# Moving the transposes of the residual next to the router matmuls that read them

**Profile.** How to read it: one execution, slowest core, us unless ns; L and a number is a source line. 1 busy time by engine, 2 the same in 40 slices (tenths; PEclk the granted TensorE clock), 3 DMA queues, 4 the chain that set the end, 5 groups by cost and what they waited for, 6 DMA issues and landing times.

```text
span 1855.5 us, 25121 instructions
## 1 busy us (share of the span) xinstructions
PE 1810.7 (98%) x8997; PEld 1504.2 (81%) x8997; DVE 1409.3 (76%) x1027; ACT 1177.7 (63%) x936; POOL 351.1 (19%) x327
## 2 busy tenths in 40 slices
PE   7999999999999999999999999999999999999997
PEld 6888888678889878888888888888888888888776
DVE  4576676553334788889889889899889888988964
ACT  4655565342232577777777777777777777777764
POOL 5223324530000502111111111111211211111000
PEclk9999999999999999999999999999999999999999
DMA  6434443343346299999999999999999999999941
GB/s 184 117 101 103 114 129 101 106 142 85 97 132 265 83 388 363 366 379 367 364 377 363 373 373 376 370 371 377 369 368 382 368 363 378 369 364 378 356 151 46
DMA packets 152888, 503.71 MB, mean 271 GB/s; under 512 B 15290, under 2 KB 75362, under 8 KB 119204
## 3 DMA queue, kind: packets, MB, share of 16 engines
q1 hardware_dynamic: 140916, 478.10, 69.5%
q0 software_dynamic: 11872, 24.83, 5.6%
q10 hardware_dynamic: 48, 0.07, 0.0%
HBM read 493.28 MB, written 25.90 MB: 280 GB/s over the span
## 4 chain that ended last, share of the span: by engine, by line
PE 84%; DVE 4%; POOL 4%; ACT 4%; issue 3%; DMA 1%; SPq 0%; POOLq 0%; DVEq 0%; ACTq 0%
PE gu_ps L2088 24%; PE dn_ps L2103 13%; PE gu_ps L2092 12%; PE gu_ps L1856 7%; PE gu_ps L1858 7%; PE gu_ps L1857 7%; PE dn_ps L2109 6%; PE et_ps L2074 3%; PE gu_ps L2256 1%; PE gu_ps L2079 1%; ACT w_hi L894 1%; PE gu_ps L1878 1%; POOL win L797 1%; POOL dx L783 1%; POOL slot_rows L822 1%
## 5 line engine op out<-in xcount | busy, mean ns | idle before, releaser
L1677 DVE TENSOR_TENSOR split_l<-ring,split_h 128x2048 fp32r<-128x2048 f32 x384 | 868.2, 2288 | 111.5 <-ACT split_h L1160 108.6
L1160 ACT ACTIVATE split_h<-ring 128x2048 fp32r<-128x2048 f32 x384 | 727.7, 1916 | 164.6 <-PE gu_ps L2092 123.9
L2088 PE MATMUL gu_ps<-split_h,xgT_h 128*128 128x512 f32 x992 | 274.8, 399 | 0.0
L2092 PE MATMUL gu_ps<-split_l,xgT_h 128*128 128x512 f32 x992 | 265.5, 389 | 0.0
L2088 PE MATMUL gu_ps<-split_h,xgT_l 128*128 128x512 f32 x992 | 265.4, 389 | 0.0
L2088 PEld LDWEIGHTS gu_ps<-split_h,xgT_l 128*128 128x128 f32 x992 | 186.2, 188 | 39.4
L2092 PEld LDWEIGHTS gu_ps<-split_l,xgT_h 128*128 128x128 f32 x992 | 186.2, 188 | 39.1
L2088 PEld LDWEIGHTS gu_ps<-split_h,xgT_h 128*128 128x128 f32 x992 | 184.1, 188 | 38.8
L1337 DVE TENSOR_TENSOR w_lo<-w_raw,w_hi 128x2048 fp32r<-128x2048 f32 (+1 forms) x45 | 102.8, 2285 | 142.7 <-ACT w_hi L894 130.1
L810 POOL COPY icur<-slots 128x1 int32 (+1 forms) x31 | 53.0, 1711 | 691.9 <-PE et_ps L2074 691.9
L2103 PE MATMUL dn_ps<-split_h,actT_h 128*128 128x512 f32 x512 | 161.2, 396 | 4.7 <-issue 4.7
(11 more groups left out here) (339 smaller groups left out, 2601.0 us busy)
## 6 DMA issues: line engine op xcount, KB each, us to landing
ring<-in_w_gate_up SPq DMA_DIRECT2D x256, 1024.0 KB, 7.2
ring<-in_w_down SPq DMA_DIRECT2D x128, 1024.0 KB, 8.2
w_raw<-in_w_in SPq DMA_DIRECT2D x28, 1024.0 KB, 5.8
arow<-acum_rows POOLq DMA_DIRECT2D x16, 512.0 KB, 6.4
w_raw<-in_w_ssd_out SPq DMA_DIRECT2D x8, 1024.0 KB, 5.8
w_raw<-in_w_in SPq DMA_DIRECT2D x9, 512.0 KB, 6.6
w_raw<-in_w_mix_out SPq DMA_DIRECT2D x4, 1024.0 KB, 8.7
wpg<-in_w_ple_gate SPq DMA_DIRECT2D x2, 2048.0 KB, 20.6
```

What stands on the lines that cost most here:

```text
L1160: a.activation(split_h[s % SPLIT][:, :], ring[s % RING][:, :], ACT.Copy).then_inc(hi_done, 1)
L1677: v.tensor_tensor(split_l[s % SPLIT][:, :], ring[s % RING][:, :], split_h[s % SPLIT][:, :].bitcast(F32), ALU.subtract).then_inc(lo_done, 1)
L2088: t.matmul(gu_ps[:, b * 512:b * 512 + 512], x[:, k, :], split_h[s][:, b * 512:b * 512 + 512], start=False, stop=False)
L2092: o = t.matmul(gu_ps[:, b * 512:b * 512 + 512], xgT_h[:, k, :], split_l[s][:, b * 512:b * 512 + 512], start=False, stop=k == KD - 1)
```

**Old kernel.**

- median of 3 runs: 1859.56 us (1857.28 to 1859.96)
- the profiled execution, its own time: 1857.28 us
- its span: 1855.5 us
- TensorE matmul, busy: 1810.7 us (98%)
- VectorE busy: 1409.3 us (76%)
- ScalarE busy: 1177.7 us (63%)
- GpSimd busy: 351.1 us (19%)
- granted clock of TensorE, mean: 0.997
- chain that ended last: PE 84%, DVE 4%, POOL 4%, ACT 4%, issue 3%, DMA 1%

**Reference program.**

```python
x = x + (g_ssd * y_ssd + g_pool * y_pool) @ w_mix_out[i]
h = rms_norm(x, ffn_norm_g[i])
...
logits = (hf @ w_router + b_router).astype(jnp.float32)
top_val, top_idx = lax.top_k(logits, TOP_K)
weights = jax.nn.softmax(top_val, axis=-1)
...
gu = xb @ w_gate_up[e] + b_gate_up[e]          # per expert, on the rows routed to it
...
y = act @ w_down[e] + b_down[e]
```

**Patch.** On TensorE, the transposes of chunk c-1 are no longer issued inside `mix_out`; for chunks 0, 1 and 2 they are issued directly ahead of that chunk's `logits`. Both tiles of chunks 1 and 2 now run without a break, and `logits(0)` and `logits(1)` come after the second tile of the following chunk instead of after its first. In ScalarE's order the copies of chunk c-1 come after `square(c)` and `root(c)` instead of ahead of them. The tail, from the second tile of chunk 3, stays as it is.

```diff
--- before.py
+++ after.py
@@ -1127,12 +1127,11 @@
                 a.activation(wx[:, c, :], wx[:, c, :], ACT.Exp).then_inc(route_exp, 1)
 
             for c in range(CH - 1):
+                square(c)
+                root(c)
                 if c:
                     for h in range(2):
                         turned_x1(c - 1, h)
-                square(c)
-                root(c)
-                if c:
                     weigh(c - 1)
             for h in range(2):
                 turned_x1(CH - 2, h)
@@ -2003,9 +2002,6 @@
                 ts = slice(c * P, c * P + P)
                 for h in halves:
                     for i in range(2):
-                        if c and h == 0 and i == 1:
-                            turned_x1(c - 1, 0)
-                            turned_x1(c - 1, 1)
                         if c == CH - 1 and h == 1 and i == 1:
                             rank(2)
                             turned_x1(c, 0)
@@ -2044,12 +2040,21 @@
             pe.sem_inc(et_free, 1)
             pe.sem_inc(chunk_used, CHUNKS)
             mix_out(0)
-            for c in range(1, CH):
-                mix_out(c, (0,))
-                logits(c - 1)
-                if c > 1:
-                    rank(c - 2)
-                mix_out(c, (1,))
+            mix_out(1)
+            for h in range(2):
+                turned_x1(0, h)
+            logits(0)
+            mix_out(2)
+            for h in range(2):
+                turned_x1(1, h)
+            logits(1)
+            rank(0)
+            mix_out(3, (0,))
+            for h in range(2):
+                turned_x1(2, h)
+            logits(2)
+            rank(1)
+            mix_out(3, (1,))
             pe.wait_ge(sid_done, CH - 1)
             first_rows((0,), range(4))
             turned_x1(3, 1)
```

**Predicted.** TensorE was taken to bound the touched stretch, 576 to 618 us; stalls of 2.1, 3.3 and 0.4 us lose 5.8, about 1 is slack, so 1859.6 + 4.7 = 1864.3 us. Predicted: 1864.0 us, between 1860.0 and 1867.5.

**After the run.** Slower: a run takes 0.62% more time than it did.

| | before | after |
|---|---|---|
| median, us | 1859.76 (1857.28 to 1863.26, 4 runs) | 1871.39 (1870.95 to 1872.67, 4 runs) |
| ratio after / before | | 1.0062, 95% interval 1.0050 to 1.0075 |
| profiled execution, its own time / its span, us | 1857.28 / 1855.5 | 1876.94 / 1875.2 |
| TensorE matmul busy, us | 1810.7 | 1821.8 |
| mean granted clock of TensorE | 0.997 | 0.990 |

The change makes the kernel slower by 11.6 us. The number of instructions is the same, 25121, and so are TensorE's 8997 matmuls; yet its busy time grew by 11 us. That is the first hint: matmuls took longer, not only waits.

The account below looks back on a forecast made before the run.

Parts of the forecast that it names:

- TensorE would wait, where, and how long: Router matmuls on TensorE wait for ScalarE's copies: stalls of about 2.1, 3.3 and, for chunk 2, 0.4 us.
- TensorE loses 5.8 us: In the stretch the change touches, TensorE's stalls for ScalarE's copies cost it 5.8 us.
- the 4.7 us of the prediction: Part of TensorE's loss that reaches the last residual, then passes on serially to the kernel's end: 4.7 us.
- about 1 us of slack absorbs part of it: At the last projection, VectorE adds 0.8 us after TensorE could hand over; about 1 us of the loss is slack.
- the first scatters would still start near 618 us: GpSimd's first scatters keep their start near 618 us despite the change.
- the last four scatters wait for the last indices: On GpSimd, the last four of 16 scatters wait for the last routing indices and move by 4 to 5 us.
- the delay passes through scatters, slot table and weight loads to the end: Behind the last residual the path is serial to the expert weights; 4.7 us pass on, the expert loop returns nothing.
- The rival, that unbroken tiles hide the stalls and the scatters stay the limit at their own pace: Unbroken projection tiles and removed VectorE waits hide stalls; weight loads start as today, 1859 us; chance of same 0.26.

**Why the prediction had the direction and missed the size.**

The main cause of the 11.6 us: TensorE is idle for 2.15 and 3.53 us, waiting for copies that now stand behind a square and a root in ScalarE's queue, and with each of the two waits its granted clock falls to 0.50 for about 6.8 us. The waits cost 6.1 us with the third, short one; the half clock cost about 6.0 us more. Together that is 12.1 us, and TensorE ended the last projection 12.1 us late. Of this 0.8 us was slack: VectorE's last addition to the residual, called the last residual here, came 11.3 us late (636.60 against 625.26 us).

- **That TensorE would wait, where, and how long: right.** The prediction took ScalarE's chain (square, mean, root, first copy) from the trace and said 2.1, 3.3 and 0.4 us. Measured were 2.15, 3.53 and 0.40 us. Two of its differences are loose: 4.05 less 0.87 us is 3.2, not 3.3, and 5.8 less 1 us of slack is 4.8, not 4.7; its sum gives 1864.3 us and its last line says 1864.0. The second wait was longer than 3.2 us because the square of chunk 2 began 1.07 us behind the start of VectorE's addition and not 0.78 us as before.
- **That "TensorE loses 5.8 us": this step failed.** It priced the idle time and let all matmuls behind it run at the speed of the trace before. There the clock was 1.00 from 592 to 640 us and TensorE's longest wait was 0.94 us; the change puts waits of 2.15 and 3.53 us in its place. With the waits kept and filled with matmuls that nobody reads, the clock stayed at 1.00 and the kernel took 1865.24 us; the changed kernel, measured beside it, took 1871.73 us, and the kernel before 1860.03 us. So 6.5 us of the loss are the clock, and 5.2 us are what the waits alone cost. That is 0.5 us from the 4.7 us of the prediction. The Trainium skill, "TensorE: Matmul & The Clock Gate", Part 1: The HAM clock gate, says that the gate sets the clock by how busy the array has been recently and knows two levels, 1.2 and 2.4 GHz. The trace agrees: 1.00 and 0.50, with the four falls of the two traces of the changed kernel between 0.5 us before and 1.1 us behind the end of the idle stretch. By that rule the clock belonged in the sum, as a term or at least as a case with a chance of its own, once the change opened waits of 2 to 3.5 us in a busy TensorE.
- **That about 1 us of slack absorbs part of it: nearly right.** Before the change the last residual began 0.8 us behind the end of TensorE's last projection, held up by VectorE's own work; after it 0.03 us. The projection ended 12.1 us late and the residual began 11.3 us late, so 0.8 us was absorbed.
- **That the first scatters would still start near 618 us: wrong in the changed kernel.** They started at 624.46 us, since the half clock delays the router matmuls of chunk 1 too; with the waits filled they started at 619.99 us. It made no difference: in a second trace of the changed kernel GpSimd was idle for 5.86 us behind the first four.
- **That the last four scatters wait for the last indices: only nearly so.** Before the change they began straight behind the twelfth scatter, at GpSimd's own pace, and less than 0.3 us later than the last indices would have let them; so it was in the second trace of the changed kernel too. In the first trace they did wait, 4.41 us. The second indices, on which the eight scatters before them depend, came 12.7 us late, the last indices 12.6 us, and the last four scatters began 12.65 us late (all in the second trace). Either delay alone would have moved them about as far.
- **That the delay passes through scatters, slot table and weight loads to the end: right.** In the second trace of the changed kernel the last residual came 12.8 us late and the weight loads were issued 12.6 us late (657.77 against 645.13 us). Of this 1.3 us was there already ahead of the touched stretch; that leaves 11.4 us, and the medians differ by 11.7 us.
- **The rival, that unbroken tiles hide the stalls and the scatters stay the limit at their own pace: fell for this change.** The scatters did run at their own pace before, but they had to wait for the later second indices. Unbroken tiles are harmless but give nothing: with TensorE's order changed and ScalarE's left as it was, the kernel took 1859.62 us against 1860.03 us, ratio 1.0003 (0.9993 to 1.0012).

The range ended at 1867.5 us. The waits alone (1865.24 us) fall inside it; the clock was outside every case that it covered.

**What to carry to other kernels.**

When a change makes a busy TensorE wait for some us, price the wait twice: its length, and the matmuls behind it at half clock, which here cost about 3 us for each of the two long waits, the one of 2.15 as well as the one of 3.53 us. The wait of 0.40 us brought no such cost, and the next part shows longer ones that did not either, so the second price is a case with a chance and not a certainty. When two engines' orders are changed together, look at the consumer's queue: what stands ahead of the copy decides the wait, and here putting ScalarE's copies back in front of one square and one root removed all of the loss that could be measured (1859.62 against 1860.03 us). To tell a wait's cost from the clock's, fill the wait with matmuls that nobody reads and compare.

**What the runs showed of the hardware that was not expected.**

The length of an idle stretch alone did not decide whether the clock fell. A wait of 2.15 us came with a fall to 0.50 in both traces of the changed kernel. At the start of the second expert, TensorE waits for VectorE in every kernel: 2.83 us before the change and 3.13 us with ScalarE's order put back, and the clock stayed at 1.00 in both; 3.10 us with the waits filled, 3.34 and 2.95 us in the two traces of the changed kernel, and it fell in all three. TensorE's timeline there, before the change and with ScalarE's order put back:

```profile
665.33 1.03 PE L2079 MATMUL gu_ps<-bparts,sel 96*128 96x512 bf16 x4 [2.83 <-DVE xgT_l L1683]
```

```profile
666.05 1.03 PE L2085 MATMUL gu_ps<-bparts,sel 96*128 96x512 bf16 x4 [3.13 <-DVE xgT_l L1683]
```

With the waits filled, and then in the first and the second trace of the changed kernel:

```profile
670.99 1.88 PE L2092 MATMUL gu_ps<-bparts,sel 96*128 96x512 bf16 x4 [3.10 <-DVE xgT_l L1682]
```

```profile
681.46 1.89 PE L2084 MATMUL gu_ps<-bparts,sel 96*128 96x512 bf16 x4 [3.34 <-DVE xgT_l L1682]
```

```profile
678.08 1.03 PE L2084 MATMUL gu_ps<-bparts,sel 96*128 96x512 bf16 x4 [2.95 <-DVE xgT_l L1682]
```

Behind waits of 3.13 and 3.10 us the same four matmuls span 1.03 us in one kernel and 1.88 us in the other. In the last row they still run at 1.00; there the clock falls 1.4 us behind the start of the row. Up to the next transposes such a fall cost 1.6 us in the filled kernel and in the second trace (7.9 and 8.0 us instead of 6.3) and 2.8 us in the first (9.2 us). It is therefore one possible source of differences of about 2 us between executions; how often it comes, and whether it comes more often in the changed kernel, was not measured.

The other surprise is in the first trace of the changed kernel alone. There VectorE's scaling of the last chunk's logits was held up for 2.9 us although the router matmuls had ended, and TensorE then waited 3.8 us:

```profile
644.86 0.25 DVE L1601 SCALAR_TENSOR_TENSOR lg<-dn_ps,rstd,brt 128x32 f32<-128x32 f32 x1 [2.92 <-remote]
```

ScalarE's last copy of transposes, ahead of it, had begun 2.1 us behind the start of its transposes, against 0.6 us in the second trace. The two delays make up the 4.4 us that this trace lost there. What held them is open. They were absent in the second trace, and a profiled execution that lies 5 us over its kernel's median should not be read for the cause of the median.
